# One pair of PSUM banks for the scores of all attention halves

## The edit

All halves put their scores into `pp[0]`, and the scores of half H are issued in step H of TensorE's loop, behind a wait for the exponential of half H-1. Before, this held for the halves below 73; from there on odd halves used `pp[3]`, and the scores of half H+1 were issued in step H, behind a wait for the exponential of half H-1.

```diff
-    TWO = 73
-
-    def score_pair(H):
-
-        return 3 if H >= TWO and H % 2 else 0
-
...
         def score(b, half):
             bi, dil, base, kc, kp = blocks[b]
-            H = 2 * b + half
-            if H == TWO:
-                e.wait_ge(s_S, NHALO + 16)
-            elif H:
-                e.wait_ge(s_exp, H if H < TWO else H - 1)
+            if 2 * b + half:
+                e.wait_ge(s_exp, 2 * b + half)
...
-                        ins = e.matmul(pp[score_pair(H)][:, o0:o0 + 128], lhsT=KT[rows, ch, t0:t0 + 127 * dil + 1:dil],
+                        ins = e.matmul(pp[0][:, o0:o0 + 128], lhsT=KT[rows, ch, t0:t0 + 127 * dil + 1:dil],
...
         for H in range(NH + 1):
             i, r = divmod(H, R)
-            if H < TWO:
+            if H < NH:
                 score(*divmod(H, 2))
-            if TWO - 1 <= H < NH - 1:
-                score(*divmod(H + 1, 2))
...
-            e.activation(out=Pexp[b % 2][:, half * 1024:(half + 1) * 1024], in_=pp[score_pair(2 * b + half)], func=AF.Exp,
+            e.activation(out=Pexp[b % 2][:, half * 1024:(half + 1) * 1024], in_=pp[0], func=AF.Exp,
```

## The program it belongs to

```python
# A: 8 heads x 64, three branches (window, dilation) = (128,1), (512,4), (2048,16)
logits = einsum('nbqhd,nbkhd->nbhqk', qb, kb) * 64 ** -0.5 + bias
p, lse = softmax_stats(logits)              # exp, and its sums
o = einsum('nbhqk,nbkhd->nbqhd', p, vb)     # per branch
o_att = mix_dilations(branches)             # weights softmax_i(lse_i)
...
heads = concatenate([o_att, y_ret])
x1 = layernorm(ALPHA * x + heads @ w_out)
h = square(relu(x1 @ w_up))
y = layernorm(ALPHA * x1 + h @ w_down)
```

## The kernel as it stood

| | |
|---|---|
| time, three runs | 1211.88, 1217.21, 1252.34 us (median 1217.21) |
| the profiled execution | 1219.9 us |
| its span, slowest core (core 2) | 1218.0 us (cores: 1195.6 to 1218.0) |
| TensorE matmul busy | 1055.6 us, 87% |
| VectorE busy | 561.2 us, 46% |
| ScalarE busy | 372.7 us, 31% |
| exponentials of the 96 halves | 106.2 us, start of the first 360.6, of the last 653.5 us |
| score matmuls | 52.0 us, 768 of 64x128 |
| mean granted TensorE clock | 0.935 |
| 575 to 598 us: TensorE busy, granted clock, DMA share | 11.52 us, 0.50, 0.93 |
| 598 to 627 us | 22.22 us, 0.76, 0.98 |
| 627 to 657 us | 16.79 us, 0.70, 0.47 |
| 657 to 694 us | 24.38 us, 0.82, 0.93 |

### Its profile

How to read it: one execution, slowest core, us unless ns; L and a number is a source line. 1 busy time by engine, 2 the same in 40 slices (tenths; PEclk the granted TensorE clock), 3 DMA queues, 4 the chain that set the end, 5 groups by cost and what they waited for, 6 DMA issues and landing times.

```text
span 1218.0 us, 21901 instructions; the slowest of 8 cores (1195.6 to 1218.0 us)
## 1 busy us (share of the span) xinstructions
PE 1055.6 (87%) x6854; PEld 529.2 (43%) x6854; DVE 561.2 (46%) x1171; ACT 372.7 (31%) x595; POOL 446.5 (37%) x600
## 2 busy tenths in 40 slices
PE   2979798999569998997667589999999999899997
PEld 0445444554235554554334234444444444344443
DVE  0133243344667987998584041462607171441027
ACT  0313222222015676777444112222130213111110
POOL 3044352330104776776325323324060605133320
PEclk9999898999679999998586789999999999899999
DMA  9985868997225678767965998639173925246301
GB/s 149 162 119 96 119 111 164 182 204 153 64 65 154 132 152 163 183 152 178 217 171 131 159 147 132 107 97 181 35 124 91 170 66 90 49 98 110 63 8 70
DMA packets 97726, 152.82 MB, mean 125 GB/s; under 512 B 27500, under 2 KB 50792, under 8 KB 97616
## 3 DMA queue, kind: packets, MB, share of 16 engines
q0 software_dynamic: 29216, 74.27, 40.6%
q1 hardware_dynamic: 66088, 68.74, 23.1%
q10 hardware_dynamic: 2312, 8.41, 1.8%
HBM read 185.78 MB, written 35.66 MB: 182 GB/s over the span
## 4 chain that ended last, share of the span: by engine, by line
PE 68%; DMA 16%; DVE 6%; issue 5%; POOL 2%; ACT 2%; SPq 0%; POOLq 0%; DVEq 0%; ACTq 0%
PE pp L1954 18%; PE pp L1926 15%; PE pp L619 15%; PE pp L1281 5%; DMA arenaX<-w_in 4%; PE pp L595 4%; DMA arenaY<-w_up 3%; PE pp L1485 2%; DMA vp<-arenaY 2%; DMA arenaY<-FSC 1%; DMA arenaY<-c_cs 1%; PE pp L1941 1%; ACT arenaX L1568 1%; DMA arenaX<-xpair 1%; DMA ATT<-arenaY 1%
## 5 line engine op out<-in xcount | busy, mean ns | idle before, releaser
L2129 POOL TENSOR_TENSOR arenaX<-arenaY 128x512 bf16<-128x512 f32 x128 | 134.1, 1051 | 338.3 <-ACT arenaY L2001 338.1
L619 PE MATMUL pp<-arenaX,arenaY 128*128 128x512 bf16 (+2 forms) x1080 | 241.7, 372 | 6.0 <-DVE arenaY L774 3.5
L619 PEld LDWEIGHTS pp<-arenaX,arenaY 128*128 128x128 bf16 x1080 | 99.8, 98 | 119.3 <-issue 22.5
L2001 ACT ACTIVATE arenaY<-pp 128x512 f32<-128x512 f32 x128 | 76.1, 597 | 202.0 <-PE pp L1926 163.9
L1568 ACT ACTIVATE arenaX<-pp,negm 128x1024 bf16<-128x1024 f32 x96 | 106.2, 1113 | 95.6 <-PE pp L1485 92.2
L875 POOL TENSOR_TENSOR arenaY<-arenaY 128x256 bf16<-128x256 f32 (+4 forms) x76 | 49.1, 646 | 234.0 <-DVE arenaY L789 232.9
L1926 PE MATMUL pp<-arenaY 128*128 128x512 bf16 x512 | 116.8, 391 | 14.8 <-DMA arenaY<-w_up 14.7
L595 PE MATMUL pp<-arenaY,arenaX 128*128 128x512 bf16 x384 | 94.5, 398 | 31.5 <-DMA arenaX<-w_in 24.4
L1926 PE MATMUL pp<-arenaX,arenaY 128*128 128x512 bf16 x512 | 116.3, 379 | 2.4 <-DMA arenaY<-w_up 2.4
L1954 PE MATMUL pp<-arenaX 128*128 128x512 bf16 x512 | 113.1, 380 | 0.0
L1954 PE MATMUL pp<-arenaZ,arenaX 128*128 128x512 bf16 x512 | 112.0, 379 | 0.0
(11 more groups left out here) (222 smaller groups left out, 1424.5 us busy)
## 6 DMA issues: line engine op xcount, KB each, us to landing
arenaY<-w_up POOLq DMA_DIRECT2D x64, 512.0 KB, 6.4
arenaX<-VV SPq DMA_DIRECT2D x69, 130.0 KB, 4.4
arenaY<-xgrp POOLq DMA_DIRECT2D x8, 1024.0 KB, 17.5
arenaX<-w_in POOLq DMA_DIRECT2D x7, 1024.0 KB, 27.3
arenaX<-xpair POOLq DMA_DIRECT2D x13, 512.0 KB, 13.9
VV<-arenaY SPq DMA_DIRECT2D x32, 130.0 KB, 8.5
OB<-arenaX SPq DMA_DIRECT2D x16, 260.0 KB, 2.7
arenaY<-OB SPq DMA_DIRECT2D x64, 65.0 KB, 2.9
```

The lines of the kernel that those rows point to most:

```text
L619: ins = e.matmul(out[:, c0:512], lhsT=x_t[:, c, :], rhs=wj[j][:, c, c0:512], start=c == 0, stop=c == 7)
L2001: e.activation(out=relu_t[hk % 2], in_=ps[bank_use(g, h, "up", k - 16 * h) % 4], func=AF.Relu).then_inc(s_rel, 1)
L2129: e.tensor_tensor(out=hT[:, k % 16, :], in0=relu_t[hk % 2], in1=relu_t[hk % 2], op=ALU.mult).then_inc(s_hT, 1)
```

## A guess before measuring

It took the lost overlap of one half's scores with the previous half's exponential as the cost: 3.8 + 5.6 + 0.5, about 10 us, on 1216 us. It predicted 1225 us, slower by 0.8%, range 1216 to 1234 us.

## Measured

New time over old: 1.0089, so slower.

Over 20 runs of each kernel the changed one took 1229.85 us in the median and the one before 1218.68 us. The ratio is 1.0089, with a 95% interval of 1.0055 to 1.0122: slower by 0.9%, or 10.8 us (0.0089 x 1218.68; 6.7 to 14.9 us by the interval).

The account below looks back on a forecast made before the run.

Parts of the forecast that it names:

- The tiles: Halves 80, 82, 84, 86: VectorE's weights wait for scores and exponential, 1.4 us per tile, 5.6 us in all.
- transposes: Transposes of turned tiles, now ahead of the scores on TensorE, add perhaps 0.5 us in all.
- The tail: Last seven exponentials: six steps of 2.04 us, 12.2 us instead of 8.4 us, so 3.8 us more.
- Ahead of the tiles: Halves 73 to 77 lose about 1 us each, counted as nothing, since the chain goes through an 8.99 us store landing.
- Behind it: Output stage after the halves: starts later, gives little back, as its loads are issued only once it has begun.
- The rival of the prediction: In the output stage, the 23.36 us wait for w_up shrinks by the delay; time stays at 1216 us.

## Looking back

### Why the prediction was right

**The main cause.** With one pair of banks, the scores of a half can't be made while the exponential of the half before still reads. Each half so takes scores and exponential one behind the other, and where an output tile runs, VectorE holds up the tile's statistics meanwhile. From the first mix matmul to the last exponential the kernel lost 10.0 us (53.80 to 63.81 us, medians of eight cores), and the time rose by 10.8 us (6.7 to 14.9). The prediction said slower by about 10 us, 1225 us with 1216 to 1234; measured were 1229.85 us. The mechanism held; some of the sizes did not, and those made up for each other.

**The tiles, predicted at 5.6 us and 0.5 us for transposes.** The reasoning was that scores then come behind a tile's mix matmuls, so that VectorE, between a residual and the statistics, waits for scores and exponential. With the second pair put back in halves 79 to 86 alone, 6.1 us came back (first mix to last exponential 63.81 to 57.73 us), just the 5.6 + 0.5 of the prediction. That the sum is so exact is luck. The prediction had 1.4 us in each tile, from a refill of 0.93 us as in the tail, and the transposes on top; measured were 1.1 and 1.3 us in the two tiles without a transposition ahead of the scores, and 1.7 and 1.5 in the two with one, 5.6 us with the transposes in them. The eight score matmuls right behind a mix took 0.41 us (core 2), where those of the tail took 0.62. The other 0.5 us is a term that the prediction didn't have: the mix matmuls of the second and the fourth tile at the lower clock, 0.2 and 0.3 us. That the cost of the wait comes of VectorE's order, and not of the bank by itself, is shown by the kernel with one pair whose weights stand behind the statistics: 4.7 of the 6.1 us came back with no second pair at all. The share of a lower clock is small. Between first and eighth residual the granted clock was 0.89 before and 0.85 after (medians of eight cores), but a core of before at 0.83 took 30.88 us against 30.37 us at 0.89, so the clock accounts for some 0.5 of the 4.5 us there (one core of before had 0.77 and 33.96 us, so a lower one still would cost more), and the kernel with the moved weights had 0.85 too and still got most of it back. The Trainium skill, in PSUM — Partial Sum Buffer, Engine vs sequencer instructions, says that the queues of ScalarE, VectorE and GpSimd are strictly first in, first out, and that matmuls start and complete in program order. By that rule a wait at one instruction holds all behind it, and the trace agrees: 1.46 us idle at the weights, with the tile's statistics, whose input is ready, behind them.

**The tail, predicted at 3.8 us.** Behind the last tile each half was to take 2.04 us, not 1.4. The step was read from the kernel before itself: halves 71 and 72, which had one pair, start 2.04 us apart, and the last seven of the two-pair stretch 8.4 us in all. After, the last seven start 12.33 us apart, and with the second pair put back in halves 87 to 95 alone, 3.9 us came back in the tail.

**Ahead of the tiles, predicted at nothing.** Halves 73 to 77 lose time, but less than the 1 us each that was stated: from the exponential of half 73 to that of half 78 it took 11.3 us after (572.48 to 583.76, core 2) and about 8.4 before, 0.6 us a half. That size was off, and it changed nothing, since the first mix waits for the store of attention rows (8.98 us landing) and their transposed load. TensorE stood idle for that load 7.2 us before and 4.8 us after, in the median. With the pair put back in halves 73 to 78 alone these halves took 8.40 us again and the wait 7.2 us again, so that the first mix came no earlier (17.88 us behind half 73, against 16.88) and the ratio stayed at 1.0078.

**Behind it, predicted to give little back.** The wait for w_up in the chain was 23.36 us before and 22.62 us after, on core 2. The rival of the prediction, that it would shrink by the delay, would have had 13 us there. The load was issued 16.9 us behind the last exponential before and 18.2 us after, so it moved with the stage. A small return isn't excluded: over the eight cores the landing has a median of 18.0 us before and 16.4 after, and from the last exponential to the end 551.0 and 549.5, with a spread of 18 us.

**The sum.** The three partial kernels add up: 6.1 + 4.1 - 0.3 = 9.9 us (the tail's kernel gave 4.08 us from first mix to last exponential, the one ahead -0.29), against 10.0 for the change as a whole. The parts are so independent, and no other part of the 23 halves is needed. The measured time itself is less sharp: its interval is 8 us wide, and the 0.8 us between 10.0 and 10.8 stay open.

### What to carry to other kernels

A second pair of PSUM banks is worth what stands behind the wait it removes: here 2.0 against 1.4 us a half behind the last tile, 1.5 us a tile where another stage's statistics stood in VectorE's order behind the weights, and nothing where a store's landing ended last. Where the banks are wanted for something else, a change of one engine's order may get back a good part: with one pair, 4.7 of the 6.1 us that the tiles had cost came back from taking the weights later. And where a kernel has both forms already, as here halves below and above 73, the price of a change can be read from its own trace. If a change is worth less than the spread of one execution, measure its stretch on every core, not the span.

### What the runs showed of the hardware

The spans of the two profiled executions were equal (1218.0 and 1217.6 us) for kernels that differ by some 10 us, since the start of half 73 lay anywhere from 560 to 594 us on the cores of these runs; the stretch from the eighth residual to the last exponential repeated within 0.3 us on the cores of each kernel, with one exception (21.89 against 21.28 to 21.29 us).

Between first and eighth residual the granted clock was 0.89 in the median in both kernels with two pairs in the tiles, and 0.82 to 0.85 in the four with one. In three of these four TensorE waited longer for VectorE ahead of the values of the second tile, 3.07 us against 1.99 on nearly every core; in the one with the weights moved it waited 2.2 us and the clock was 0.85 all the same, so what lowered it isn't shown. Eight mix matmuls of 128x512 took 3.57 us at a clock of 0.50 (1.2 GHz) and 1.89 us at 1.00 (2.4 GHz).

The Trainium skill, in TensorE: Matmul & The Clock Gate, HAM oscillation — how this bites in real kernels, tells of another kernel in which "Adding PSUM double-buffering gave no further gain". In the kernel here a second pair was worth 10.0 of 63.81 us, and nothing in halves 73 to 78, where a landing ended last.
